# One core, hybrid decoder layer: a filler moved between two waits, four-part norm signals, two weight tiles computed inside a softmax

### What is the reference?

```python
h = rms_norm(x, norm_mix);  proj = h @ w_in          # conv, DeltaNet, attention queries, gates
c  = swish(layer_norm(causal_depthwise_conv(glu)))   # 1024 channels
o  = gated_delta(q, k, v, g, beta, state)            # 16 heads of 128, a recurrence in chunks
xa = memory_attention(xq, mem_k, mem_v)              # 4 heads of 256, 256 memory tokens
merged = sig(g_c) * (c @ w_conv_out) + sig(g_d) * (o @ w_dn_out) + sig(g_x) * (xa @ w_xa_out)
x = x + merged @ w_out
x = x + peer_ffn(rms_norm(x, norm_ffn))              # 8 heads x 16 experts per token, by top-k of product keys
y = rms_norm(x, norm_final)
```

### What does the change do?

There are three edits. In the head loop, the three fillers behind the second unit's value matmul become one ahead of its wait and two behind. In attention, TensorE computes gate tiles 0 and 1 of the first merge round between the last head's scores and the wait for its softmax; their loads are issued as soon as slots 0 and 1 are free, and the first merge round is taken out of the loop. In the first block's norm, VectorE signals after each four of the 16 multiplications, and TensorE's first query tile waits for each four; the later counts of `norm_ready` move by three.

```diff
@@ sync @@
-            with sp.Fori(0, KT) as i:
+            for j in range(5):
+                load("merge0", io["w_merge"], 0, 0, j, 7 + j if j < 2 else AHEAD)
+            with sp.Fori(1, KT) as i:
                 for j in range(5):
                     load("merge0", io["w_merge"], 5 * i, i, j)
@@ tensor, head @@
                 mat(ps[7][:, 2 * P:3 * P], kn[:, P:2 * P], s1, start=True, stop=True).then_inc(ks_done, 1)
+                fill(1)
                 pe.wait_ge(r_ready, 2 * h + 2)
                 mat(ps[7][:, 0:P], tt[:, 1, :], vb[:, 1, :], start=True, stop=True).then_inc(u_done, 1)
-                fill(3)
+                fill(2)
@@ tensor, attention @@
                 if a + 1 < AH:
                     queries(a + 1)
+                else:
+                    for k in two:
+                        arrived("merge0", k, 0)
+                        project(ps[k][:, 0:N0], k, h0)
                 pe.wait_ge(pn_ready, a + 1)
@@ tensor, merge0 @@
-            with pe.Fori(0, KT) as i:
-                arrived("merge0", 0, i)
-                project(ps[0][:, 0:N0], 0, h0, free=((gate_done, 3 * i),))
-                arrived("merge0", 1, i)
-                project(ps[1][:, 0:N0], 1, h0)
+            def first_block(i, gates=True):
+                if gates:
+                    arrived("merge0", 0, i)
+                    project(ps[0][:, 0:N0], 0, h0, free=((gate_done, 3 * i),))
+                    arrived("merge0", 1, i)
+                    project(ps[1][:, 0:N0], 1, h0)
...
+            first_block(0, gates=False)
+            with pe.Fori(1, KT) as i:
+                first_block(i)
@@ tensor, pq0 @@
-            pe.wait_ge(norm_ready, 5)
...
-                project(ps[4 + b][:, 0:N0], m % 4, h0, free=((q_read[b], m // 2),))
+                if m == 0:
+                    for kt in range(KT):
+                        if kt % 4 == 0:
+                            pe.wait_ge(norm_ready, 5 + kt // 4)
+                        last = mat(ps[4][:, 0:N0], ring[:, 0, kt * P:(kt + 1) * P], h0[:, kt, :], start=kt == 0, stop=kt == KT - 1)
+                    last.then_inc(tiles_done, 1)
+                else:
+                    project(ps[4 + b][:, 0:N0], m % 4, h0, free=((q_read[b], m // 2),))
...
-                pe.wait_ge(norm_ready, 6 if n == 0 else 7)
+                pe.wait_ge(norm_ready, 9 if n == 0 else 10)
@@ scalar, attention @@
-                act.wait_ge(tiles_done, min(FIRST["att"] + 6 * a + 8, FIRST["att"] + 6 * AH))
+                act.wait_ge(tiles_done, min(FIRST["att"] + 6 * a + 8, FIRST["merge0"] + 2))
@@ vector, norm @@
-            finish_norm(3, x0, h0, C_FFN, N0, 5)
+            mean_square(3, ps[5][:, 0:N0], N0)
+            inverse_root(3, N0)
+            for k in range(4):
+                normalize(x0, h0, C_FFN, N0, range(4 * k, 4 * k + 4))
```

### What did one profiled run look like?

One profiled execution on the slowest core, in us unless ns is written; L12 is line 12 of the kernel. 1 busy time (PEld: TensorE's weight loads), 2 busy tenths in 40 slices (PEclk: granted clock), 3 DMA queues, 4 the chain that ended last, 5 costly groups with the idle time before them and its releaser, 6 DMA issues.

```text
span 3727.5 us, 50183 instructions
## 1 busy us (share of the span) xinstructions
PE 3126.9 (84%) x17686; PEld 2090.6 (56%) x17686; DVE 1775.4 (48%) x4187; ACT 613.4 (16%) x1632; POOL 789.8 (21%) x891
## 2 busy tenths in 40 slices
PE   8999999999997999998999999888665666665564
PEld 7766777777775689998888787655300000000000
DVE  2397666665664310007333333368944444444544
ACT  1001222222221100001111111121212111111111
POOL 1000111212121000001222222223333333333332
PEclk9998999999998999999999999988755555555555
DMA  5434333333332488886999999999999999999997
GB/s 192 142 126 141 116 122 120 121 118 119 120 114 83 179 287 293 294 287 234 413 417 418 417 419 418 411 408 417 364 414 416 418 418 415 416 416 415 413 416 295
DMA packets 203479, 1096.07 MB, mean 294 GB/s; under 512 B 27360, under 2 KB 69216, under 8 KB 75952
## 3 DMA queue, kind: packets, MB, share of 16 engines
q0 software_dynamic: 92160, 671.13, 43.8%
q1 hardware_dynamic: 104096, 401.31, 30.0%
q10 hardware_dynamic: 7120, 22.22, 1.5%
HBM read 1062.88 MB, written 31.70 MB: 294 GB/s over the span
## 4 chain that ended last, share of the span: by engine, by line
PE 43%; DMA 29%; DVE 16%; issue 8%; ACT 2%; POOL 1%; DVEq 0%; SPq 0%; ACTq 0%; POOLq 0%
PE psum L520 25%; DMA branches<-in_peer_u,idx 24%; PE psum L586 8%; DMA ring<-in_peer_u,idx 4%; DVE branches L1894 2%; PE psum L953 2%; DVE branches L1403 2%; DVE branches L1506 2%; DVE ring L1894 1%; PE psum L649 1%; PE psum L658 1%; PE psum L655 1%; PE psum L347 1%; DVE rs L1600 1%; POOL ring L1982 1%
## 5 line engine op out<-in xcount | busy, mean ns | idle before, releaser
L1894 DVE CUSTOM_DVE_ANT_0 ring<-ring,psum 128x1024 f32<-128x1024 f32 x480 | 566.8, 1219 | 632.1 <-DMA ring<-in_peer_u,idx 578.2
L520 PE MATMUL psum<-hT,ring 128*128 128x128 f32 (+2 forms) x4800 | 797.8, 327 | 23.6 <-DMA ring<-in_w_glu 13.3
L520 PEld LDWEIGHTS psum<-hT,ring 128*128 128x128 f32 x4800 | 715.1, 195 | 98.9 <-issue 22.9
L936 PE MATMUL psum<-shared,selb 24*128 24x512 bf16 x1280 | 305.2, 524 | 452.7 <-DVE dots L1894 440.2
L586 PE MATMUL psum<-hT,ring 128*128 128x320 f32 x2112 | 623.0, 437 | 9.9 <-DMA ring<-in_w_att 7.7
L936 PEld LDWEIGHTS psum<-shared,selb 24*128 24x128 bf16 x1280 | 56.6, 96 | 1021.9 <-DVE dots L1894 918.1
L586 PEld LDWEIGHTS psum<-hT,ring 128*128 128x128 f32 x2112 | 383.6, 192 | 153.1 <-issue 21.0
L1263 ACT ACTIVATE ge<-dots 128x1 f32<-128x1 f32 x320 | 94.4, 295 | 1522.3 <-DVE dots L1894 1489.5
L1894 DVE CUSTOM_DVE_ANT_0 branches<-branches,psum 128x1024 f32<-128x1024 f32 x160 | 189.0, 1219 | 245.1 <-DMA branches<-in_peer_u,idx 224.7
L520 PE MATMUL psum<-branches,ring 128*128 128x128 f32 (+1 forms) x2048 | 294.3, 302 | 0.0
L2002 POOL DMA_INDIRECT ring<-in_peer_u,idx x240 | 227.5, 948 | 290.8 <-DVE dots L1894 253.4
(11 more groups left out here) (402 smaller groups left out, 2890.3 us busy)
## 6 DMA issues: line engine op xcount, KB each, us to landing
ring<-in_w_merge SPq DMA_DIRECT2D x160, 1024.0 KB
ring<-in_w_head SPq DMA_DIRECT2D x64, 1024.0 KB
ring<-in_w_outp SPq DMA_DIRECT2D x32, 1024.0 KB
ring<-in_w_pq SPq DMA_DIRECT2D x32, 1024.0 KB
ring<-in_w_att SPq DMA_DIRECT2D x24, 1024.0 KB, 7.1
ring<-in_w_mem SPq DMA_DIRECT2D x16, 1024.0 KB
ring<-in_w_glu SPq DMA_DIRECT2D x16, 1024.0 KB
out_qkv_out<-ring ACTq DMA_DIRECT2D x16, 520.5 KB
```

What stands on the lines that cost most here:

```text
L520: last = mat(out, ring[:, j, (k0 + kt) * P:(k0 + kt + 1) * P], src[:, kt, :], start=kt == 0, stop=kt == kts - 1)
L936: last = mat(ps[q][:, :], selb[32 * q:32 * q + 24, j, :], hb[32 * q:32 * q + 24, g_, :], start=True, stop=True)
L1894: v.tensor_tensor_reduce(out=u, in0=u, in1=x, scale=1.0, scalar=0.0, op0=ALU.mult, op1=ALU.add, accum_out=dots[:, g_, j, half_:half_ + 1]) ...
```

### How long did it take before?

| what | value |
|---|---|
| three runs, median | 3724.34 us (3720.75 to 3725.97) |
| the profiled execution, its own time | 3729.36 us |
| its span, first to last instruction | 3727.5 us |
| TensorE busy | 3126.9 us, 84% |
| VectorE busy | 1775.4 us, 48% |
| ScalarE, GpSimd busy | 613.4 us and 789.8 us |
| bytes moved | 1096 MB, 294 GB/s over the span |

### What happened to the run time?

New time over old: 0.9974, so close to no change.

The changed kernel takes 3713.99 us, the median of 8 runs (3709.6 to 3717.89), and the kernel before 3722.99 us in 8 runs of the same session. The ratio is 0.9974 with a 95% interval of 0.9964 to 0.9983: 9.0 us less, 0.26%, between 6 and 13 us. The profiled execution took 3715.18 us, with a span of 3713.4; that is 14.1 us less span than the one profiled before, 5 us more than the medians differ.

A forecast was written before the change was run, and what follows sets the result against it. Full DMA engines bound the gather stage, which begins only after one chain through TensorE; the edits shorten that chain. 8.1 + 0 + 4.4 = 12.5 us off the 3724.3 us median gave 3711.8 us, range 3704 to 3719.

The forecast's parts named there:

- Head loop: Head loop: one filler ahead of the value wait and two behind shorten each head by 0.54 us, 8.1 us in all.
- Merge tiles: Last attention softmax: the two early tiles gain 0, as TensorE waits for their weights; bounds 5.8 us gained, 3.1 lost.
- T0: Last attention softmax: when TensorE starts merge tile 0, put at 1317.7 us, after its last byte at 1316.9 plus 0.8.
- cold restart: Merge tiles: TensorE restarts at 1.2 GHz after its idle time, costing 2.8 us on top of 7.14 for two tiles.
- Norm: First block's norm: four signals let TensorE start its query tile sooner, gaining 4.4 us, between 3.2 and 5.5 by clock.
- four releases: Norm, a sign: L1325 releases TensorE four times, with a first gap of 2.9 us.
- Pass-through: Whole kernel: time saved on TensorE's chain ahead of the gather stage reaches the end in full, 12.5 us.
- Rival D: Gather stage: a shifted start lowers its DMA rate, 1.2% or 23 us, giving 3735 us, slower; chance 0.03.
- Rival A: Attention: merge weights arrive early, near 1314.7 us, gaining up to 5.8 us there, total 3705 us; chance 0.15.

The follow-up runs named there:

- one tile in flight: The changed kernel with merge tile 0 loaded early and tile 1 only once tile 0 has been computed: 3714.82 us, run once.
- loads first: The changed kernel with the loads of merge tiles 0 and 1 issued ahead of the last two value tiles and the keys: 3708.03 us.
- one tile early: The changed kernel with only merge tile 0 loaded early, tile 1 waiting again for the last scores: 3711.92 us, run once.
- half tile ahead: The loads first kernel with TensorE's wait for the last attention output copy moved behind the first half of merge tile 2: 3703.11 us.

### Why the prediction held, and where it did not

The forecast was 3711.8 us in 3704 to 3719, faster by more than 0.2%; measured 3713.99 and 9.0 us less. The sum was 12.5 us, the measured gain 9.0, and the interval of the ratio allows 6 to 13. A part of the closeness in absolute terms is luck: the median of the kernel before was 3724.34 us when the forecast was made and 3722.99 in the runs beside the changed kernel, and from there the same sum gives 3710.5.

**Head loop: 8.1 us forecast**, 7.8 us in the trace, 8.2 us over eight kernels against three, 7.4 us in the total of the edit alone. The two intermediate numbers came out as worked out: 1.41 us from L690 to L693 and L643's wait unchanged. The wait left at the value matmul was forecast at 0.2 us at most; the matmul's record shows none, that of its weight load still 0.41 us. The argument that carried the forecast was that both ends of TensorE's loop start from the same instruction.

**Merge tiles: 0 forecast, a loss of 0.8 to 1.0 us measured.** The mechanism was right: the idle time changed its releaser from the softmax to a DMA, and the clock fell with it. The term that was mis-sized is "with 0.8 us until the semaphore is seen (my estimate) TensorE starts at T0 = 1317.7", for which the prediction named no row. The wait was 5.76 us and not 4.5, which on the clock of the old trace is 1318.9. The last byte had been counted for 1316.9, on the clock of the new trace 1309.2, and fifteen of the sixteen signals came at 1309.18 to 1309.82: for these the count and the lag of up to 0.8 us hold. The sixteenth came at 1311.22, and the prediction had nothing that could hold back one engine alone. The cold restart gave part of this back: the two tiles took 9.47 us where 7.14 + 2.8 = 9.94 had been counted. 1.2 us later and 0.5 us shorter make the 0.8 us by which tile 2 came later.

The Trainium skill ("DMA: Bandwidth & Descriptors", section "Anatomy of one DMA — SWDGE (gpsimd) path") counts about 2.0 us of fixed cost on a transfer from GpSimd's path, most of it behind the last byte. By that estimate T0 was 1318.9, the measured value. The signals show that it came about in another way here: these loads are SyncE's, fifteen signals were there within 0.6 us of the counted last byte, and tile 1 of the kernel with one tile in flight was usable 0.3 us after its last byte.

The Trainium skill ("TensorE: Matmul & The Clock Gate", section "HAM oscillation — how this bites in real kernels") says that TensorE waiting for its next tile falls to half clock. The changed kernel's 0.50 in the window from 1311 us, behind its wait, and the 7.25 us of the two tiles in the kernel with the loads first, which does not wait, agree.

**Norm: 4.4 us forecast as the mean of 3.2 and 5.5.** It was 4.2 us in the changed kernel (10.72 to 6.54), 5.5 where the clock held, 3.0 where it fell at once, and 4.4 in the total of the norm alone. The two ends were worked out rightly. Of the four releases that it expected, only the first shows as a wait; the others are within the tile, which took 4.06 us at full clock for 3.57 us of matmuls. That the changed kernel itself landed near the middle is luck: the prediction had the clock either up or down, and here it fell within the tile.

**Pass-through.** Stage F is 96.3 to 97.6 us in all kernels and G 1937.4 to 1941.7, and G is not longer where it began earlier: what is saved ahead of it arrives at the end, within the 4 us by which G differs. Rival D has no support. Rival A wanted the engines to take the merge tiles' packets between those of the value tiles; they did not (in the changed kernel the last value tile's sixteenth signal came at 1307.02 and merge tile 0's first at 1309.18), and only the order of the issues, in the kernel with the loads first, put the weights at hand.

**The scatter.** The profile before was a poor zero: it lay 5 us above its median then, for which the forecast allowed, and 3.2 us of the 14.1 between the profiles are stage G's.

### What carries over to other kernels?

Filling an idle gap with matmuls whose weights must still be loaded only pays if the load is issued early enough in its queue: count the bytes in front of it, at the rate the trace shows, add up to 0.6 us until fifteen signals are there, and up to 1.6 us more if a packet of code falls into the load, as it did here in each kernel that issued the early tile behind the value tiles. Where one engine waits twice in a loop, move a filler from where it covers more than needed to where it covers less, and check that both ends of the loop's other chains start behind the same instruction. Compare small changes by the lengths of stages between the same instructions, not by the span: there 1 us is plain that drowns in 5 us of scatter in the total. Look at the granted clock of the stage first, since it alone moved two of the stages by 2.7 and 2.9 us with unchanged code.

### What did the runs show of the hardware?

The clock accounts for much of the scatter ahead of the gather stage. Stage B with one and the same loop comes in two lengths, 789.5 to 789.9 and 792.5 to 792.6, and stage C in two, 111.7 to 112.2 and 113.9 to 114.6, and they go together. From 2 us ahead of the end of B to 3 us behind it the granted clock is 0.50 in the four kernels with the long C (before, changed, tile loads first, one tile early) and 1.00 in the nine others. The last 15 us of stage B, where the last head runs without fillers, show it: first the changed kernel, then the one with the heads' edit alone.

```profile
1175.50:1190.50 15.00, 10.14 (x58) 8.02 (x56) 3.30 (x8) 2.37 (x7) 1.04 (x1) 0.86 0.00 1
```

```profile
1171.00:1186.00 15.00, 9.50 (x63) 7.39 (x61) 4.39 (x11) 2.36 (x7) 1.04 (x1) 1.00 0.00 1
```

The same work with the same gaps of 0.4 to 0.7 us ran at 2.4 GHz throughout in one execution and lost the clock in the other. The 2.98 us gap of the norm likewise lost it in six of the eight kernels that have the edit and no warming (stage E 12.8 and more), and not in the other two. In the GLU stage TensorE ran at 1.2 GHz behind a gap of 2.30 us in one trace (norm alone, 268 us) and at 2.4 behind one of 2.91 us in another (half tile ahead, 249 us). Idle time of 4.08 us and more between two matmuls was followed by 1.2 GHz each time, in all thirteen traces, up to the gather stage. Thirteen matmuls of no use in the norm's gap cost nothing, since their engine had nothing else to do, and the clock held in both kernels that have them.

The other fact is the late signal: a load of 1 MB was usable 0.3 us after its last byte by the count of the bytes (tile 1 of one tile in flight), and 2.1 us after the bulk where one packet of code had fallen into the load (tile 0 of the same kernel).
